# A seventh set of expert weights, six experts outside the table, and another order of steps

**Profiler page.** One profiled execution on the slowest core, in us unless ns is written; L12 is line 12 of the kernel. 1 busy time (PEld: TensorE's weight loads), 2 busy tenths in 40 slices (PEclk: granted clock), 3 DMA queues, 4 the chain that ended last, 5 costly groups with the idle time before them and its releaser, 6 DMA issues.

```text
span 755.2 us, 11084 instructions
## 1 busy us (share of the span) xinstructions
PE 645.0 (85%) x3977; PEld 364.5 (48%) x3977; DVE 293.2 (39%) x867; ACT 142.4 (19%) x236; POOL 73.1 (10%) x109
## 2 busy tenths in 40 slices
PE   4589998697999999994799699999669999499852
PEld 3357775475973444541345254454325445155342
DVE  2429946234541333351434144343304433123343
ACT  3131113103421221210112022122102212012202
POOL 4000311901010010010000010001001001000000
PEclk9899999699799999996999899999969999799967
DMA  8999553944966999999999799999979999999702
GB/s 279 406 409 391 222 223 130 394 169 154 384 271 251 421 419 419 419 421 419 399 419 419 314 412 417 420 420 418 420 322 414 416 420 419 420 418 421 280 2 62
DMA packets 48239, 261.60 MB, mean 346 GB/s; under 512 B 6615, under 2 KB 10319, under 8 KB 23335
## 3 DMA queue, kind: packets, MB, share of 16 engines
q1 hardware_dynamic: 42082, 249.87, 81.9%
q0 software_dynamic: 5616, 10.42, 3.7%
q10 hardware_dynamic: 485, 0.57, 0.2%
HBM read 263.42 MB, written 4.12 MB: 354 GB/s over the span
## 4 chain that ended last, share of the span: by engine, by line
PE 67%; DMA 23%; DVE 3%; SPq 3%; ACT 1%; issue 1%; POOL 1%; DVEq 0%; ACTq 0%
PE gu_ps L1653 26%; DMA gu_w<-in_w_up 18%; PE y_ps L1686 9%; DMA w_in_sb<-in_w_in 5%; PE bank L1586 3%; PE y_ps L1458 3%; PE gu_ps L1458 3%; PE bank L1587 3%; PE bank L1458 3%; PE gu_ps L1575 2%; PE bank L1400 2%; PE gu_ps L1400 2%; PE y_ps L1400 2%; PE gu_ps L1604 1%; PE gu_ps L1525 1%
## 5 line engine op out<-in xcount | busy, mean ns | idle before, releaser
L1653 PE MATMUL gu_ps<-gu_w,xg 128*32 128x512 f32 (+2 forms) x1312 | 223.0, 627 | 46.7 <-DMA gu_w<-in_w_up 46.2
L1653 PEld LDWEIGHTS gu_ps<-gu_w,xg 128*32 128x32 f32 (+2 forms) x1312 | 72.9, 128 | 194.1 <-issue 194.1
L1686 PE MATMUL y_ps<-d_w,hidT 128*32 128x512 f32 (+2 forms) x656 | 109.4, 596 | 0.5 <-ACT hidT L801 0.5
L1138 DVE TENSOR_TENSOR hidg<-silg,gu_ps 128x256 f32<-128x256 f32 x30 | 18.6, 618 | 206.8 <-ACT silg L799 206.8
L1586 PE MATMUL bank<-scat,y_lo 128*128 128x288 f32 x240 | 77.2, 340 | 2.6 <-DVE y_lo L1220 2.6
L672 POOL DMA_INDIRECT x_rows<-h_rows,slot_i x30 | 32.1, 1070 | 449.9 <-DVE slot_v L1205 445.9
L1299 DVE TENSOR_TENSOR acc<-bank,acc 128x288 f32<-128x288 f32 x120 | 54.9, 457 | 36.8 <-PE bank L1587 33.0
L1587 PE MATMUL bank<-scat,y_hi 128*128 128x288 f32 x240 | 68.1, 299 | 0.0
L1220 DVE SCALAR_TENSOR_TENSOR y_lo<-y_ps,slot_v,y_hi 128x1024 fp32r<-128x1024 f32 x30 | 38.5, 1284 | 56.2 <-ACT y_hi L809 56.2
L809 ACT ACTIVATE y_hi<-y_ps,slot_v 128x1024 fp32r<-128x1024 f32 x30 | 33.4, 1114 | 129.0 <-PE y_ps L1686 129.0
L1686 PEld LDWEIGHTS y_ps<-d_w,hidT 128*32 128x32 f32 (+2 forms) x656 | 32.4, 122 | 52.0 <-issue 51.0
(11 more groups left out here) (335 smaller groups left out, 588.8 us busy)
## 6 DMA issues: line engine op xcount, KB each, us to landing
gu_w<-in_w_gate SPq DMA_DIRECT2D x64, 1024.0 KB, 14.5
gu_w<-in_w_up SPq DMA_DIRECT2D x64, 1024.0 KB, 17.2
d_w<-in_w_down SPq DMA_DIRECT2D x64, 1024.0 KB, 17.6
ada<-in_w_ada SPq DMA_DIRECT2D x6, 4096.0 KB, 20.9
w_in_sb<-in_w_in SPq DMA_DIRECT2D x1, 4608.0 KB, 30.8
w_out_sb<-in_w_out SPq DMA_DIRECT2D x1, 4096.0 KB, 16.0
w_in_sb<-in_w_in SPq DMA_DIRECT2D x1, 3072.0 KB, 37.6
x_keep<-xT SPq DMA_DIRECT2D x1, 1152.0 KB, 6.0
```

What stands on the lines that cost most here:

```text
L1653: ins = nc.tensor.matmul(gu_ps[rows_of_part[t], 0, :], tokens_of(step, t, k), gu_w[part.slot][:, :, k, :], start=(k == 0), stop=(k == C - 1))
L1686: ins = nc.tensor.matmul(y_ps[rows_of_part[t], cols], hidT[:, f, rows_of_part[t]], d_w[part.slot][:, f, cols], start=(f == 0), stop=(f == ...
```

**Timings so far.**

| | before |
|---|---|
| median of 3 runs | 756.2 us |
| the profiled execution, its own time | 756.94 us |
| its span in the trace | 755.2 us |
| PE busy | 645.0 us (85%) |
| DVE busy | 293.2 us (39%) |
| DMA traffic | 261.60 MB, mean 346 GB/s |
| the chain that ended last | PE 67%, DMA 23% |

**Task.**

```python
gates = jnp.zeros((t, N_EXPERTS), jnp.float32).at[rows, idx].set(wts)   # 8 of 64 are not zero

def expert_step(acc, ew):
    wg, wu, wd, g = ew                       # 1024x256, 1024x256, 256x1024
    hid = jax.nn.silu(x @ wg) * (x @ wu)
    return acc + (g[:, None] * (hid @ wd)), None

routed, _ = lax.scan(expert_step, jnp.zeros_like(x), (w_gate, w_up, w_down, gates.T))
shared = (jax.nn.silu(x @ ws_gate) * (x @ ws_up)) @ ws_down
```

**Change tried.** One more expert (number 58) is fixed, and the capacity list has one rank of 64 less. This expert, "brief", has a seventh buffer of its own: gate and up weights at 152 KB, down weights at 144 KB, where later y_hi and y_lo lie. It is used in step 0 alone. Its gate and up weights are loaded after h_tok and xT, which lie there, have been written to memory; its down weights after the shared expert's products. The first three steps now hold only fixed experts, and the 27 steps behind them come in another order. The number of steps stays 30; 58 table experts remain of 59.

```diff
-FIXED = 5
-CAPS = ((224,) * 1 + (160,) * 3 + (128,) * 2 + (96,) * 6 + (64,) * 15 + (32,) * 32)
+FIXED = 6
+CAPS = ((224,) * 1 + (160,) * 3 + (128,) * 2 + (96,) * 6 + (64,) * 14 + (32,) * 32)
...
-ORDER = "NNQWNQNTTQWTTNTNTQWWQNTQWWQ"
+ORDER = "NNNNQQTNWQWQWTTWTNTTQNTQWWQ"
...
-    steps = [[Part(fixed[i], 0), Part(fixed[i + 1], 0)] for i in range(0, FIXED - 1, 2)]
-    steps.append([Part(fixed[-1], 0), rest[HALF].pop(0)])
+    brief = fixed.pop()
+    brief.slot, brief.use = SLOTS, 0
+    steps = [[Part(brief, 0), Part(fixed[0], 0)]]
+    steps += [[Part(fixed[i], 0), Part(fixed[i + 1], 0)] for i in range(1, len(fixed), 2)]
...
+        gu_w.append(at(152, "gu_brief", [P, 2, C, F]))
+        d_w.append(at(144, "d_brief", [P, FC, D]))
...
             load_d(LOADS[5])
+            sp.wait_ge(h_rows_out, 48)
+            sp.wait_ge(x_kept, 16)
+            load_gu(BRIEF)
             sp.wait_ge(tab_ready, 1)
-            started = LOADS[:EARLY]
+            started = LOADS[:EARLY] + [BRIEF]
             for step in STEPS_L:
...
                 for load in new:
                     if load.follows_shared:
                         sp.wait_ge(psum_full, J.full(f"sd{C - 1}"))
+                        load_d(BRIEF)
                     elif load.after >= 0:
                         sp.wait_ge(y_full, load.after + 1)
                     load_d(load)
```

More of the change, by code:

```diff
@@ L117, in plan_steps @@
             h.slot = h.load.slot
-    return steps, loads
+    return steps, loads, brief
 class Jobs:
@@ L220, in layer @@
     J = plan_jobs()
-    STEPS_L, LOADS = plan_steps()
+    STEPS_L, LOADS, BRIEF = plan_steps()
     NSTEP = len(STEPS_L)
@@ L406, in layer @@
         lowmask = sem("lowmask")
-        gu_in = [sem(f"gu_in{i}") for i in range(SLOTS)]
-        d_in = [sem(f"d_in{i}") for i in range(SLOTS)]
+        gu_in = [sem(f"gu_in{i}") for i in range(SLOTS + 1)]
+        d_in = [sem(f"d_in{i}") for i in range(SLOTS + 1)]
         h_rows_out = sem("h_rows_out")
```

**Forecast.** The prediction took expert weight transfers to bound the kernel where the change acts. An early loss of 3.3 us less 9.4 us of closed gaps gave -6.1 us, so 750 us, range 744 to 759.

**Effect.** New time over old: 1.0058, so slower.

The changed kernel takes 760.69 us, the median of 20 runs (756.93 to 764.03); the kernel before took 756.08 us in the 20 runs beside it (753.65 to 758.23). The ratio is 1.0058, 95% interval 1.0042 to 1.0074: slower by 4.6 us. The prediction said 750 us.

A forecast was written before the change was run, and what follows sets the result against it.

The forecast's parts named there:

- what bounds the kernel: Where the change acts: transfer of expert weights, 3.15 MB an expert at about 420 GB/s, 7.5 us; TensorE about 14 us a step.
- the early loss: Around step 0: late down weights leave the weight queue full 20 us later; less what is already loaded, 3.3 us lost.
- two experts and two row gathers: Early part: loads already done by the time the queue is full, credited 15 us and 1.7 us against the 20 us lost.
- the gaps of the old order: Quad steps 12 and 20: all six buffers taken, weight queue idle in three 10 us stretches; closing them wins 9.4 us.
- The other side as forecast: Whole kernel: new order has gaps as large as the old, early loss stays, 760 us; slower was given 0.19.

**Why the prediction was wrong.**

**The main cause of the measured time** is where the down weights of the seventh buffer stand in SyncE's program. They are issued behind the gate and up load for position 13 (an expert first used in step 3), which waits until step 0's gate and up products are done, though step 0's own down product is the one that needs them. TensorE stands still for 9.65 us, the buffers come free late, and from 250 to 260 us the DMA engines move 105 GB/s where they moved 418 before. With that one transfer issued at 226.66 us instead of 235.96 the kernel took 748.7 us instead of 760.7; with the old order of steps the same edit took it from 766.5 to 755.7 us.

**Right: what bounds the kernel.** The prediction counted the idle time of the weight transfers and their bytes. Within each order of the steps, the less a kernel had moved by 280 us the later it ended: 29.5, 33.4 and 34.7 MB in the new order, 760.7, 752.0 and 748.7 us.

**Right in mechanism, wrong in size: the early loss.** The prediction named this wait, and put it at 3.3 us net: the queue full from 257.5 us instead of 237.5, against two experts and two row gathers that are in memory by then. With the old order kept, the seventh buffer alone made the kernel 9.9 us slower. Two terms were too small. The prediction let step 0's down product start at 244.5 us; it began at 246.01. And it gave that product no price of its own, as if it took the 3.65 us of before; it took 6.46 us. After standing still TensorE ran at a granted clock of 0.50, the lower level of 1.2 GHz: single matmuls of this product took 1.06 us, and 0.59 us once the clock was back at 1.00, near 252 us. So step 0 ended at 252.5 us, 11.7 us later than before, where the forecast had a delay of 7.5 us. Step 1 and the loads behind it (issued from 260.51 us, hence full from about 262) came some 5 us later than counted: 3.3 + 5 = 8.3 us for the changed kernel. In the kernel with the old order, on which the 9.9 us were measured, the product began at 246.66 us and took 5.03 us, and the queue was full from 261.3 us, 3.8 us later than counted: 3.3 + 3.8 = 7.1 us of the 9.9. By its bytes that kernel was 3.6 MB behind the kernel before at 280 us, which is 8.7 us at 420 GB/s. The rest isn't resolved. The Trainium skill, "TensorE: Matmul & The Clock Gate", section "What's actually happening", says that the throttled state is the default and that activity releases it; the trace agrees: 0.50 after 9.65 us without a matmul, and 1.00 from 252 us on, after step 0's down product had run for 6 us.

**Wrong: that the gaps of the old order lie on the path in full.** The prediction expected the new order to close gaps in which the weight queue idled, and counted their whole mean share, 9.4 us, as won, "all on the path". The gaps did close, and by 680 us the new order alone had moved 3.7 MB more than the kernel before (8.9 us at 420 GB/s). But the kernel became only 4.6 us faster (5.8 and 7.0 us in the two other pairs that differ in the order alone, with the seventh buffer and its down weights late or early, where the bytes gave 7.8 and 9.9). Read from the traces: the share of busy DMA engines is a mean over 16, and a step waits for the last of them. The last load for which TensorE waits long, over 10 us in all six kernels, belongs to step 26; what follows takes TensorE 45 us to the last step in each, with no wait for a load over 1.1 us. With the new order alone this load landed 5.2 us earlier than before (648.57 us against 653.73), not 8.9. By then 187.3 MB had been moved since 180 us instead of 185.7 MB, with the same loads ahead of it in the queue: some engines were further ahead with later loads while the slowest still worked on this one. That is 3.8 us at 420 GB/s, and 5.2 + 3.8 = 9.0 us. The two other pairs show the same, 187.4 against 185.6 MB and 187.4 against 185.5 MB. So do the drains of the last loads: with the new order alone the share falls from 691.5 to 701 us, in the kernel before from 703 to 707 us (there the next transfers hide what may be left). The Trainium skill, "DMA: Bandwidth & Descriptors", section "Why a DMA increments its semaphore by 16 and not by 1", says that a transfer runs on up to 16 engines that finish independently and counts as done when the last has; the long drain agrees with it. That the engines are further apart with the new order is measured; that the gaps had let the lagging ones catch up is argued from it; no run isolated it, and which engines lag the traces don't show.

**The sum.** Forecast 3.3 - 9.4 = -6.1 us. Measured, each alone against the kernel before: +9.9 and -4.6, which add up to +5.3; the two together made +4.6 us. So the parts add up to within the spread of the runs, and the sign turned because one term was a third of its true size and the other twice its own.

**The other side as forecast** ("the new order has gaps of its own, and the early loss stays, for 760 us") met the time by luck: the gaps did not come back, the early loss was larger.

**What to carry to other kernels.**

When one engine issues all transfers in program order, a transfer stands behind every wait that is written above it. Ask for each new load which step needs it first and whether a wait on that same step, or on one just before, lies ahead of it in the program; here one line's place was worth 12 us. When such a stall falls on TensorE, price what runs after it at the lower clock too, and follow the delay through to the buffers that it frees and the loads that wait for them. Take a gap in the mean share of the DMA engines as the most that closing it can win: here it gave 4.6 us of 8.9, 5.8 of 7.8 and 7.0 of 9.9, by the bytes of the three pairs.

**What the runs showed of the hardware.**

- A transfer of 1 MB issued at 235.96 us, behind 2.1 MB issued from 235.09 us, let its product begin only at 246.01 us. For 3.15 MB, 420 GB/s alone gives 7.5 us.
- Step 0's down product, 16 matmuls, took 3.65 us at a granted clock of 1.00 and 6.46 us after 9.65 us of standing still. In the kernel with the old order it took 5.03 us after 9.77 us, as the clock was back at 1.00 from about 250 us, two microseconds earlier.
- Under an unbroken stream of loads the mean share of the 16 DMA engines fell over 9 us at the end (691.5 to 701 us), where a stream with gaps fell over 4 us before other transfers set in (703 to 707 us). When the same load had landed, near 650 us, 187.3 to 187.4 MB had been moved in the three kernels without the gaps and 185.5 to 185.7 MB in the three with them (counted from 180 us).
